# Plain fp32 operands for the query and output products of the cross attention

### What is the reference?

```python
x = x + merged @ w_o[i]
x = x + memory_cross_attention(rmsnorm(x, norm_xattn[i]), rmsnorm(mem, norm_mem[i]), xa_wq[i], xa_wkv[i], xa_wo[i])
x = x + peer_ffn(rmsnorm(x, norm_ffn[i]), peer_wq[i], peer_k1[i], peer_k2[i], peer_u[i], peer_v[i])

def memory_cross_attention(h, mem, wq, wkv, wo):
    q = (h @ wq).reshape(b, l, XA_HEADS, XA_HEAD_DIM)          # wq: 1024 x 256
    ...
    s = jnp.einsum('blhd,bmhd->bhlm', q, k).astype(jnp.float32) * (XA_HEAD_DIM ** -0.5)
    p = jax.nn.softmax(s, axis=-1).astype(h.dtype)
    o = jnp.einsum('bhlm,bmhd->blhd', p, v).reshape(b, l, XA_WIDTH)
    return o @ wo                                             # wo: 256 x 1024
```

### What was edited?

Units 84 to 87 join the plain fp32 units. ScalarE and GpSimd no longer split them. The normed and transposed activations of the query product are written once, unsplit, into a new fp32 buffer: ScalarE writes token tile 0, VectorE token tile 1. The attention's output is copied once, unsplit, into another. The release of the ring buffers of these units moves from "low part made" to "used by TensorE".

```diff
-WHOLE = range(U_UQKVX, U_GAB)
+WHOLE = [*range(U_UQKVX, U_GAB), *range(U_XQ, UNITS)]
...
+        hx32, ox32 = cut(arena, 5120, KT, SEQ), cut(arena, 7168, 2, SEQ)
...
-                weights_lo(WHOLE[-1] + 1, UNITS)
+                weights_lo(U_GAB, U_XQ)
...
+            xT = (hx32,)
...
+                        elif src is xT:
+                            pe.wait_ge(hx_tile0.sem, at(hx_tile0, kt // 4 + 1))
+                            pe.wait_ge(hx_tile1.sem, at(hx_tile1, kt // 4 + 1))
...
-                columns_T(J_XQ, U_XQ, hT, ready=4)
+                columns_T(J_XQ, U_XQ, xT, ready=0)
...
-                    rows_N(lambda tt: job(J_XO + 2 * c + tt), U_XO + c, 1, 2, HALF, bT,
+                    rows_N(lambda tt: job(J_XO + 2 * c + tt), U_XO + c, 1, 2, HALF, (ox32,),
...
-                weights_hi(U_XQ + 3)
+                weights_hi(U_XQ)
                 norm_root(ms_ready.at(L, 3), 1)
-                norm_hi(lambda k: xT_full.at(L, 8 + k), pr("g_x"))
+                for half in range(2):
+                    act.wait_ge(xT_full.sem, xT_full.at(L, 8 + 2 * half + 1))
+                    for k in range(4):
+                        kt = 4 * half + k
+                        i = A(hx32[:, kt, 0:P], M[half][:, k * P:(k + 1) * P], ACT.Copy, scale=pr("g_x")[:, kt:kt + 1])
+                    i.then_inc(hx_tile0.sem, 1)
...
-                norm_T(lambda k: hi_made.at(L, 6 + k), pr("g_x"))
+                for half in range(2):
+                    dve.wait_ge(xT_full.sem, xT_full.at(L, 8 + 2 * half + 2))
+                    for k in range(4):
+                        kt = 4 * half + k
+                        i = TS(hx32[:, kt, P:2 * P], M[2 + half][:, k * P:(k + 1) * P], pr("g_x")[:, kt:kt + 1], None,
+                               ALU.mult)
+                    i.then_inc(hx_tile1.sem, 1)
...
-                    cut_in_two(b_hi[:, 0:2, ts], b_lo[:, 0:2, ts],
-                               M[2 + tt][:, 0:2 * P].rearrange("p (j t) -> p j t", j=2)).then_inc(ox_ready.sem, 1)
+                    V.tensor_copy(ox32[:, :, ts], M[2 + tt][:, 0:2 * P].rearrange("p (j t) -> p j t", j=2)).then_inc(
+                        ox_ready.sem, 1)
```

More of the change, by code:

```diff
@@ L78 @@
 ROW = 2 * D
-WHOLE = range(U_UQKVX, U_GAB)
+WHOLE = [*range(U_UQKVX, U_GAB), *range(U_XQ, UNITS)]
 SPLIT = UNITS - len(WHOLE)
 def split_no(n):
-    return n if n < WHOLE[0] else n - len(WHOLE)
+    return n if n < U_UQKVX else n - (U_GAB - U_UQKVX)
 class Signal:
@@ L234, in build @@
         xn_ready = sig("xn_ready", 8, 2)
-        xT_full, hi_made, hT_ready = sig("xT_full", 16, 4), sig("hi_made", 14, 4), sig("hT_ready", 12, 4)
+        xT_full, hi_made, hT_ready = sig("xT_full", 16, 4), sig("hi_made", 10, 4), sig("hT_ready", 8, 4)
         hT32_late = sig("hT32_late", 2)
+        hx_tile0, hx_tile1 = sig("hx_tile0", 2), sig("hx_tile1", 2)
         tile_done = sig("tile_done", 7)
@@ L520, in peer_query @@
                     if first and half == 0 and kt % 4 == 0:
-                        pe.wait_ge(hT_ready.sem, hT_ready.at(L, 10 + kt // 2))
+                        pe.wait_ge(hT_ready.sem, hT_ready.at(L, 6 + kt // 2))
                     q = slice(kt * SEQ + half * P, kt * SEQ + (half + 1) * P)
@@ L875, in weights_hi @@
                 def weights_hi(upto):
-                    for n in range(max(made[0], WHOLE[-1] + 1), min(upto, UNITS)):
+                    for n in range(max(made[0], U_GAB), min(upto, U_XQ)):
                         act.wait_ge(unit_in[n % RING].sem, unit_in[n % RING].at(L, 16 * (n // RING + 1)))
@@ L1030, in _ @@
                           M[(4, 0)[tt] + kb][:, :], ACT.Copy).then_inc(pTx_ready.sem, 1)
-                assert made[0] == UNITS
+                assert made[0] == U_XQ
                 def peer_hi(h):
@@ L1676, in _ @@
                 norm_rows(x, root_ready.at(L, 4), gain=gnat)
-                norm_T(lambda k: hi_made.at(L, 10 + k), None)
+                norm_T(lambda k: hi_made.at(L, 6 + k), None)
                 dve.wait_ge(sk_ready.sem, sk_ready.at(L, 1))
```

### What does the profiler show before the change?

One profiled execution on the slowest core, in us unless ns is written; L12 is line 12 of the kernel. 1 busy time (PEld: TensorE's weight loads), 2 busy tenths in 40 slices (PEclk: granted clock), 3 DMA queues, 4 the chain that ended last, 5 costly groups with the idle time before them and its releaser, 6 DMA issues.

```text
span 2172.8 us, 26301 instructions
## 1 busy us (share of the span) xinstructions
PE 1806.6 (83%) x7490; PEld 1095.8 (50%) x7490; DVE 1527.7 (70%) x3151; ACT 984.3 (45%) x2371; POOL 902.1 (42%) x646
## 2 busy tenths in 40 slices
PE   5999997488788788787889999874888888788886
PEld 5868996344244244332458699863343343343332
DVE  5895385676877876867758934846777777778765
ACT  5447443344444444444444464442444444444443
POOL 1016765134344444344410176832444444444462
PEclk9999999789999999999999999986999999999999
DMA  4334443199999999999933443514999999999997
GB/s 179 116 129 137 153 165 126 65 422 421 422 422 422 422 422 422 422 421 420 395 107 116 135 151 132 184 47 178 421 421 421 422 422 422 422 422 422 419 412 299
DMA packets 103429, 655.95 MB, mean 302 GB/s; under 512 B 11440, under 2 KB 11440, under 8 KB 35504
## 3 DMA queue, kind: packets, MB, share of 16 engines
q0 software_dynamic: 73728, 536.90, 59.5%
q1 hardware_dynamic: 29616, 117.98, 15.9%
HBM read 652.74 MB, written 2.10 MB: 301 GB/s over the span
## 4 chain that ended last, share of the span: by engine, by line
PE 19%; DVE 11%; DMA 11%; issue 3%; ACT 2%; DVEq 2%; POOL 2%; ACTq 0%; POOLq 0%
DMA arena<-in_table,idx 11%; PE psum L545 8%; PE psum L404 3%; DVE psum L1313 2%; PE psum L405 2%; PE psum L406 2%; POOL arena L352 1%; PE psum L403 1%; DVE arena L1504 1%; ACT gates L1064 1%; DVE xn L1117 1%; PE psum L416 1%; DVE arena L1471 0%; ACT small L1061 0%; PE psum L719 0%
## 5 line engine op out<-in xcount | busy, mean ns | idle before, releaser
L545 PE MATMUL psum<-arena,gates 128*128 128x512 f32 x2048 | 1004.1, 637 | 264.6 <-ACT gates L1064 263.9
L352 POOL DMA_INDIRECT arena<-in_table,idx x512 | 600.3, 1173 | 815.2 <-PE psum L545 602.9
L1313 DVE CUSTOM_DVE_ANT_0 psum<-arena,xn 128x1024 f32<-128x1024 f32 x512 | 631.7, 1234 | 290.1 <-DMA arena<-in_table,idx 258.0
L545 PEld LDWEIGHTS psum<-arena,gates 128*128 128x128 f32 x2048 | 387.3, 200 | 848.6 <-ACT gates L1064 485.4
L371 POOL TENSOR_TENSOR w_lo<-ring,w_hi 128x1024 fp32r<-128x1024 f32 x112 | 290.9, 2613 | 352.7 <-ACT w_hi L881 352.2
L1059 ACT ACTIVATE small<-small 128x1 f32<-128x1 f32 x512 | 102.7, 201 | 558.8 <-DVE small L1313 558.3
L404 PE MATMUL psum<-h_hi,w_hi 128*128 128x256 f32 x800 | 240.4, 300 | 3.0 <-DVE h_lo L1163 2.9
L405 PE MATMUL psum<-h_lo,w_hi 128*128 128x256 f32 x800 | 226.7, 283 | 0.0
L406 PE MATMUL psum<-h_hi,w_lo 128*128 128x256 f32 x800 | 226.6, 283 | 0.0
L1064 ACT ACTIVATE gates<-const,small 128x128 f32<-128x128 f32 x512 | 205.6, 402 | 36.4 <-issue 0.9
L881 ACT ACTIVATE w_hi<-ring 128x1024 fp32r<-128x1024 f32 x112 | 118.0, 1065 | 115.8 <-PE psum L406 93.1
(11 more groups left out here) (299 smaller groups left out, 2123.3 us busy)
## 6 DMA issues: line engine op xcount, KB each, us to landing
ring<-in_units SPq DMA_DIRECT2D x176, 512.0 KB, 3.5
zs<-in_wq SPq DMA_DIRECT2D x16, 1024.0 KB, 8.9
arena<-in_table,idx POOLq DMA_INDIRECT x512, 12.8
par<-in_par SPq DMA_DIRECT2D x2, 799.0 KB, 6.4
arena<-in_mem SPq DMA_DIRECT2D x1, 1024.0 KB, 6.5
x<-in_x SPq DMA_DIRECT2D x1, 1024.0 KB, 8.6
memT_scratch<-arena SPq DMA_DIRECT2D x1, 1024.0 KB, 5.0
uT<-in_g_ffn SPq DMA_DIRECT2D x2, 512.0 KB, 6.0
```

The lines of the kernel that those rows point to most:

```text
L352: pool.indirect_dma_start(out=rows[:, k % SLOTS, :], out_offset=None, in_=table_d, in_offset=bass.IndirectOffsetOnAxis(ap=idx[:, tt, k:k + ...
L545: m = nc.tensor.matmul(M[2 * tt + half][:, :], diag[:, k % 4, :], rows[:, k % SLOTS, D + half * HALF:D + (half + 1) * HALF], start=(first ...
L1313: V.tensor_tensor_reduce(out=junk, in0=rows[:, s, 0:D], in1=xn[:, tt, :], scale=1.0, scalar=0.0, op0=ALU.mult, op1=ALU.add, accum_out=act_ ...
```

### What were the times without the change?

| | |
|---|---|
| time, median of 3 | 2175.98 us (2174.82 to 2177.22) |
| profiled execution: its time, its span | 2174.57 us, 2172.8 us |
| TensorE matmul busy | 1806.6 us (83%) |
| VectorE busy | 1527.7 us (70%) |
| ScalarE busy | 984.3 us (45%) |
| GpSimd busy | 902.1 us (42%) |
| GpSimd, low parts of weights | 112 instructions, 290.9 us |
| layer 0: first gathered row of the expert stage issued | 425.60 us |

### What was predicted before the run?

The prediction took a serial chain of products, once a layer, to bound the kernel. Savings of 1.2, 3.9 and 1.1 us made 6.2 a layer, 12.4 in all: 2176.0 to about 2163.6, predicted 2164 us, range 2158 to 2170.

### Did it help?

New time over old: 0.9976, so close to no change.

| | before | after |
|---|---|---|
| time, median of 9 runs each | 2175.98 us | 2171.21 us |
| ratio, 95% interval | | 0.9976 (0.9967 to 0.9985) |
| profiled execution: its time, its span | 2174.57, 2172.8 us | 2169.43, 2167.6 us |
| matmul records on TensorE | 7490 | 7442 |
| tail of layer 0, third addition after the w_o product to first gather | 67.60 us | 64.68 us |

A forecast was written before the change was run, and what follows sets the result against it.

The forecast's parts named there:

- Where the change acts: Tail of each layer: a serial chain of products binds, the expert stage starts when it ends; TensorE did not wait for GpSimd's low parts.
- The row squares: VectorE's row squares, each layer: 2.48 us beside GpSimd's subtraction, 1.22 with GpSimd idle; the subtraction disappears, 1.2 us less.
- Writing the query product's input side by side: Query product's input: ScalarE and VectorE work side by side on one token tile each; last four pieces take 1.1 us, to 369.3.
- The price of a plain fp32 matmul: Plain fp32 matmuls of 256 columns: pitch 137.6 / 608 = 0.226 us, and one replaces three split ones.
- query stage: Query product, each layer: side-by-side input and one matmul for three make the output ready near 372.1, 3.9 us less.
- The output product: Output product, each layer: VectorE's two low parts fall away, two matmuls replace six per half tile; 1.1 us less.
- The slower side: Transposes and peer query product: low granted clock at half rate returns 6 to 8 us a layer, about 2179; chance slower 0.03.
- The sum: Three terms in each layer's tail: 6.2 us a layer, 12.4 in all, from 2176.0 to about 2163.6.

### Why was the prediction wrong?

**Where the change acts: right.** The forecast said that the chain through the tail sets the end, and that TensorE did not wait for GpSimd's low parts. Both hold: GpSimd idled 11 us before its last subtraction, and in the profiled executions the two tails (from the third addition behind the w_o product to the first gathered row) became 2.9 and 2.8 us shorter, while the kernel was 4.8 us faster by the medians.

**The row squares: right.** The forecast took 1.2 us a layer because a VectorE square ran while GpSimd subtracted the low part of a weight unit (2.48 us against 1.22). In the changed kernel it takes 1.22 us. With only that one subtraction moved out of the way, and nothing else changed, it took 1.23 us, and the stage 4.78 us for 6.02, in both layers. The Trainium skill, "SBUF — State Buffer", section "Who interferes with whom", says that a VectorE instruction with two SBUF inputs shares a port with a GpSimd instruction that reads SBUF, under an exclusive lock. The trace agrees: the square, which reads x as both of its inputs, began at 358.81, the subtraction ended at 360.21, and the square ended at 361.29, so 1.08 us of it lay behind the release.

**Writing the query product's input side by side: right.** ScalarE and VectorE each write one token tile, eight pieces in 2 x 1.13 us on VectorE, instead of sixteen high parts followed by sixteen low ones. In layer 0 the query product starts 3.87 us after the normed rows and not 5.44: 1.6 us earned.

**The price of a plain fp32 matmul: wrong, and the main cause of the missing gain.** One matmul of 256 columns in plain fp32 costs 0.45 us and not the 0.226 that the forecast took. The forecast divided the busy time of the plain fp32 group, 137.6 us, by its 608 records and took the result for one matmul, cheaper than the three split ones it replaces. But the profile writes two records for each plain fp32 matmul: that group is 19 units x 8 matmuls x 2 layers = 304 calls. One call costs 0.45 us, three split ones 3 x 0.12 = 0.36. The whole count shows it too: TensorE's records fell by 48, that is 24 a layer, 48 to 32 in the query product and 24 to 16 in the output product; with one record a call they would have fallen by 96. So neither product became shorter. The query product went from 5.7 us of records to 7.6, the output product from 5.4 to 7.3. Of the 3.9 us that the forecast gave to the query stage 0.4 to 0.5 were left: 1.6 us of earlier start less 1.2 us of longer product. With half of the matmuls of both products left out, so that each took the time that the forecast had given the whole one, the kernel took 2162.9 us instead of 2171.2, near the 2164 that was forecast. The Trainium skill, "FP8 and Floating Point Precision", section "TensorE Precision Notes", says that true fp32 is four passes through the array. By that rule, the trace agrees: a call of 256 columns took 0.45 us, 3.8 times the 0.12 of one split matmul, and a product split in three needs three of those.

**The output product: wrong for the same reason.** The forecast took 1.1 us a layer, from the dropped low parts and from two matmuls for six. VectorE waited 1.19 us for the two, 1.21 for the six, and the stage from the copied output to the next normed rows became 0.06 and 0.27 us shorter. With the output product alone in plain fp32 it took 11.23 and 11.17 us (11.21 and 11.42 before), and the kernel 2173.5 us, which is not to be told from before. The shorter copies did bring VectorE's first addition forward, from 3.94 and 4.16 us behind the first copy to 3.56 in both layers, with the peer query's low part (2.3 us) still in between. But from the first addition to the third, which waits for the product, it was 2.82 us and not 2.49: TensorE starts the second half of the product when the first addition has freed its buffer, and the first half tile of it now took longer. Before, TensorE had waited there for the addition (0.77 us in layer 0, 0.94 in layer 1); in plain fp32 the first half of the product lasted about as long as VectorE took to get there, and the view shows no wait. With half of both products left out TensorE waited 1.49 us in layer 0, and the stage fell to 10.43 and 10.30 us.

**The slower side.** The forecast's way there was a low granted clock after a shorter query product. The product did not get shorter. In layer 0 only its start ran low: the granted clock was 0.55 from 366.08 to 367.50 and 1.00 from there to its end, so the clock does not explain the 7.7 us. In the transposes and the peer query product that follow, where the forecast's way put 6 to 8 us more a layer, the stage changed from 13.23 to 13.03 us in layer 0 and from 13.38 to 14.18 in layer 1.

**The sum.** In the profiled pair the squares gave 1.25 us a layer, the query stage 0.4 to 0.5 and the output stage 0.1 to 0.3: 3.7 us in both layers, where the forecast had 12.4. The two tails together became 5.7 us shorter and the spans 5.2. The other 2.0 us of the tails lie in stages that the change does not touch: the attention between the two products gave 0.7 and 1.5 us, in which the granted clock differed, and the stages behind gave 0.5 in layer 0 and lost 0.8 in layer 1. Whether any of that belongs to the change is open, as told below; the 4.8 us of the medians, 3.3 to 7.2 by their interval, are in keeping with 3.7 alone and with more.

### What carries over to other kernels?

Before the busy time of a group is divided by its count, count the calls in the code: here a plain fp32 matmul of 256 columns showed as two records, and at 0.45 us it cost more than the 0.36 of the three matmuls of its split form. Unsplit operands still paid where the splitting itself lay on the chain: two engines could then write the operand side by side (1.6 us a layer), and the subtraction beside the row squares fell away (1.25 us a layer). Ask for each part of such a change whether it earns its own place; here the kernel with the query product alone in plain fp32 took 2172.0 us, which cannot be told from the 2171.2 of both.

### What did the runs show of the hardware that was not expected?

**The granted clock differed in a stage that nothing had changed.** In the stage from the query read to the copied attention output, TensorE does little between its product and the transposes. Windows of that stage in layer 1, before, then after; the columns are busy time (records) of PE, PEld, DVE, ACT and POOL, the granted clock as a share of 2.4 GHz, the DMA share and GB/s:

```profile
1446.00:1451.50 5.50, 2.24 (x19) 1.50 (x17) 2.82 (x6) 3.70 (x11) 0.00 (x0) 1.00 0.00 0
1451.50:1455.50 4.00, 1.97 (x8) 1.57 (x8) 2.65 (x4) 3.05 (x14) 0.00 (x0) 0.70 0.02 4
1455.50:1459.60 4.10, 3.88 (x27) 3.55 (x29) 0.16 (x1) 2.84 (x4) 0.00 (x0) 0.50 0.00 0
```

```profile
1442.00:1448.00 6.00, 2.47 (x19) 1.53 (x17) 2.85 (x7) 3.90 (x11) 0.00 (x0) 1.00 0.00 0
1448.00:1451.00 3.00, 1.50 (x7) 1.51 (x8) 2.23 (x4) 2.38 (x10) 0.00 (x0) 0.73 0.00 0
1451.00:1454.40 3.40, 3.26 (x33) 2.69 (x33) 0.57 (x2) 2.49 (x5) 0.00 (x0) 0.73 0.02 5
```

Before, TensorE ran the value products at the lower level of 1.2 GHz to the end (0.50). After, the level rose again on the way (0.73), and the stage took 11.86 us and not 13.40. In the twelve tails of the six profiled kernels the stage took between 11.80 and 12.16 us six times and 12.68 to 13.41 us six times. Whether the change has a part in it is open. All four tails of the two kernels whose whole query product is in plain fp32 are short ones, and only one of the six tails of the three kernels that split it; but with half of its matmuls left out there was one of each, 13.06 in layer 0 and 11.93 in layer 1. Each kernel has one profile, and no run changed this stage alone.

**VectorE's copies beside GpSimd fell differently from profile to profile.** In layer 1 the stretch from the start of the SSD norm's rows to the third addition after the w_o product has the same products and additions in all of these kernels; only the splitting of the last weight units, at its end, falls away in some. It took 66.72 us before and 68.50 after, 68.72 with only the subtraction of one unit moved, 68.45 and 69.38 with the output or the query product alone in plain fp32, and 66.99 with half of the products. In it VectorE splits four merged tiles beside GpSimd's subtractions, and its copy of 512 columns takes 0.43 or about 2.5 us. Before, layer 1:

```profile
1389.09 0.43 DVE L1147 CAST b_hi<-arena 128x512 fp32r<-128x512 f32 x1
...
1393.18 2.47 DVE L1147 CAST b_hi<-arena 128x512 fp32r<-128x512 f32 x1
```

The short one fell into a pause of GpSimd, from 1388.5 to 1389.7; after, GpSimd had no pause there and the copy in its place took 2.48 us. The first of the four copies was short in the two kernels whose stretch took about 67 us, and long in the other four. Since each kernel has one profile, whether the pause comes with a kernel or with an execution stays open. In the profiled pair it is 1.8 us in favour of the kernel before.
